# Two attentions taken by pairs of heads: scores on two row groups, V stationary on two column groups, the causal mask in the bias tile

**Profiler page.** How to read it: one execution, slowest core, us unless ns; L and a number is a source line. 1 busy time by engine, 2 the same in 40 slices (tenths; PEclk the granted TensorE clock), 3 DMA queues, 4 the chain that set the end, 5 groups by cost and what they waited for, 6 DMA issues and landing times. The chain is left out here.

```text
span 3180.2 us, 36619 instructions
## 1 busy us (share of the span) xinstructions
PE 3100.8 (98%) x14028; PEld 2517.4 (79%) x14028; DVE 1637.3 (51%) x2249; ACT 1107.7 (35%) x1432; POOL 111.1 (3%) x182
## 2 busy tenths in 40 slices
PE   6999989999999999999999999999999998999999
PEld 5888868888788887767788877777888877788887
DVE  7545565444653346643533345675544557655363
ACT  4322233222332223343432233353433336444242
POOL 0100001000000000000000000000000002000000
PEclk8999989999999999989999999999999999999999
DMA  7646416554453222311223222321332322223222
GB/s 282 221 152 191 162 51 227 172 172 132 140 184 99 93 93 67 102 45 37 87 95 100 94 91 80 121 92 61 98 99 86 106 85 82 86 86 99 99 89 76
DMA packets 99107, 360.52 MB, mean 113 GB/s; under 512 B 11040, under 2 KB 11424, under 8 KB 98992
## 3 DMA queue, kind: packets, MB, share of 16 engines
q1 hardware_dynamic: 76944, 277.08, 26.6%
q0 software_dynamic: 22048, 81.83, 8.0%
HBM read 356.74 MB, written 2.13 MB: 113 GB/s over the span
## 5 line engine op out<-in xcount | busy, mean ns | idle before, releaser
L660 DVE TENSOR_TENSOR wl<-raw,wh 128x1024 fp32r<-128x1024 f32 x501 | 612.3, 1230 | 1062.6 <-ACT wh L376 1061.3
L1168 PE MATMUL PS<-HH,wh 128*128 128x512 f32 x2488 | 982.9, 395 | 16.5 <-issue 5.6
L1168 PE MATMUL PS<-HL,wh 128*128 128x512 f32 x2488 | 971.5, 390 | 0.0
L1168 PE MATMUL PS<-HH,wl 128*128 128x512 f32 x2488 | 971.3, 390 | 0.0
L376 ACT ACTIVATE wh<-raw 128x1024 fp32r<-128x1024 f32 x501 | 523.9, 1055 | 1243.6 <-PE PS L1168 1185.9
L1168 PEld LDWEIGHTS PS<-HH,wh 128*128 128x128 f32 x2488 | 468.8, 188 | 121.1 <-issue 11.7
L1168 PEld LDWEIGHTS PS<-HL,wh 128*128 128x128 f32 x2488 | 469.2, 189 | 102.6 <-issue 5.7
L1168 PEld LDWEIGHTS PS<-HH,wl 128*128 128x128 f32 x2488 | 469.0, 189 | 98.2
L1168 PE MATMUL PS<-AH,wh 128*128 128x512 f32 x848 | 330.2, 389 | 4.5 <-DVEq L1094 3.2
L1168 PE MATMUL PS<-AH,wl 128*128 128x512 f32 x848 | 330.0, 389 | 0.0
L1168 PE MATMUL PS<-AL,wh 128*128 128x512 f32 x848 | 330.0, 389 | 0.0
(11 more groups left out here) (220 smaller groups left out, 2871.5 us busy)
## 6 DMA issues: line engine op xcount, KB each, us to landing
raw<-in_stream SPq DMA_DIRECT2D x501, 512.0 KB, 3.4
acc<-in_stream POOLq DMA_DIRECT2D x86, 512.0 KB, 4.7
piece<-in_stream POOLq DMA_DIRECT2D x42, 512.0 KB, 4.6
TB<-in_alibi POOLq DMA_DIRECT2D x16, 640.0 KB, 4.2
arena<-in_stream SPq DMA_DIRECT2D x16, 512.0 KB, 11.8
TB<-negcum POOLq DMA_DIRECT2D x16, 256.0 KB, 3.6
arena<-in_x SPq DMA_DIRECT2D x1, 2048.0 KB, 11.2
out<-acc SPq DMA_DIRECT2D x1, 1024.0 KB, 4.2
```

The source lines that it names most:

```text
L660: TT(wl[:, r, :], raw[:, r, :], wh[:, r, :].bitcast(F32), ALU.subtract).then_inc(lo_done, 1)
L1168: mm = MM(PS[g % 2][:, j, :], l, x, start=(first and i == 0), stop=(last and i == 2))
```

**Starting point.**

| | before |
|---|---|
| median of 3 runs | 3175.31 us (3174.5 to 3180.17) |
| profiled execution | 3182.08 us, span 3180.2 us |
| TensorE matmuls busy | 3100.8 us (98%) |
| VectorE busy | 1637.3 us (51%) |
| ScalarE busy | 1107.7 us (35%) |
| GpSimd busy | 111.1 us (3%) |
| mean granted TensorE clock | 0.985 |
| first attention, TensorE's first score matmul of head 1 to the first matmul of the projection | 1355.24 to 1483.52 us |
| second attention, the same | 2051.94 to 2158.35 us |

**Computes.**

```python
# fox_attention, per head h and block of 128 queries
s = einsum('bhqd,bhkd->bhqk', q, k[:kv_end]) + cum_f[q] - cum_f[k]
p = softmax(where(mask, s, -inf));  o = einsum('bhqk,bhkd->bhqd', p, v)
# hybrid, heads A: softmax over log(count(dist)) - slope*dist + q.k
# hybrid, heads B (differential)
s = einsum('bqhce,bkhce->bhcqk', qs, kf) * (E ** -0.5)
s = where(dist >= 0, s - sl * dist, NEG_INF);  p = softmax(s, axis=-1)
attn = p[:, :, 0] - lam * p[:, :, 1]
o = einsum('bhqk,bkhe->bqhe', attn, vf)          # then rms_norm over 128
y = concat([oa, ob]) @ w_out
```

**Change tried.** Both attentions go by pairs of heads. The scores of a pair alternate between partitions 0 to 63 and 64 to 127 of Q and K and go to separate banks. For `fox` and the dilated heads V (64 columns) becomes the stationary operand, on columns 0 to 63 for one head and 64 to 127 for the other, and the transposed probabilities stream through it, so that the output of a pair has the head channels on the partitions; `turn_pair` is gone for these. The row sums' reciprocals are broadcast over partitions by 8 float32 matmuls for each pair, ScalarE copies the output and VectorE multiplies. The mask matmul goes: GpSimd adds the mask to the diagonal blocks of the bias tile, which is now loaded in four pieces for each head of `fox`. For the differential heads VectorE combines the two probability maps of a pair before the transposes, so that one map of ten blocks is transposed and multiplied with V, and ScalarE takes the sums of squares. Score tiles move to another buffer and hold two pairs; the bias tile holds four heads. The diff is cut to the new code (added lines); what it replaces stands in the kernel above.

```diff
@@ -30,7 +30,16 @@
...
+ROUNDS = ((0, 2), (3,), (1,))
+BLOCKS = [(kt, qt) for kt in range(4) for qt in range(kt, 4)]
+KT_AT = (0, 4, 7, 9)
+T_PLAIN = ((4, True), (5, False), (6, False), (7, True), (4, False))
+T_COMBINED = ((4, True), (5, True), (6, False))
+COMBINED = 4
...
-        SP_ = sb("SP_", [128, 2, 1280])
-        PTS = sb("PTS", [128, 10, 128])
-        TB = sb("TB", [128, 2, 1280])
+        PTS = sb("PTS", [128, 20, 128])
+        TBa = sb("TBa", [128, 2, 1280])
+        TBb = sb("TBb", [128, 1280])
...
-        OT = acc[:, 0, 0:1024].rearrange("p (s q w) -> p s q w", s=2, q=4)
-        OTMP = acc[:, 0, 1024:1536].rearrange("p (q w) -> p q w", q=4)
+        accf = acc[:, :, :].rearrange("p a c -> p (a c)")
+        SP_ = accf[:, 0:5120].rearrange("p (s c) -> p s c", s=4)
+        OT = accf[:, 5120:6144].rearrange("p (s q w) -> p s q w", s=2, q=4)
+        OT_flat = lambda pair: OT[:, pair % 2, :, :].rearrange("p q w -> p (q w)")
+        TB = [TBb[:, :], piece[:, 0:1280], TBa[:, 0, :], TBa[:, 1, :]]
+        SQ_JUNK = piece[:, 1280:1536].bitcast(BF16).rearrange("p (q w) -> p q w", q=4)
...
+        def plain(fox, i):
+            return fox or i < COMBINED
+        def before(pair, a, b):
+            n = PAIRS + COMBINED
+            return a * min(pair, n) + b * max(pair - n, 0)
+        def t_rounds(fox, i):
+            return T_PLAIN if plain(fox, i) else T_COMBINED
...
+                    for i in range(PAIRS):
+                        pair = st["a"] // 2 + i
+                        if pair >= 2:
+                            pl.wait_ge(s_ready, 8 * (pair - 1))
+                        if i == 1:
+                            pl.wait_ge(qk_done, 2 * st["q"])
+                        for u in range(2):
+                            h, slot = 2 * i + u, 2 * (pair % 2) + u
+                            if st["fox"]:
+                                for qt in range(4):
+                                    w = 128 * (qt + 1)
+                                    pl.dma_start(TB[slot][:, SEG[qt]:SEG[qt + 1]],
+                                                 negcum[h:h + 1, 0:w].broadcast_to((128, w))).then_inc(bias_in[slot], 16)
+                            else:
+                                table = h if h < 8 else 8 + (h - 8) // 2
+                                pl.dma_start(TB[slot], A["alibi"][table, :, :]).then_inc(bias_in[slot], 16)
+                        for u in range(2) if st["fox"] else ():
+                            slot = 2 * (pair % 2) + u
+                            pl.wait_ge(bias_in[slot], 64 * (i // 2 + 1))
+                            for qt in range(4):
+                                diagonal = TB[slot][:, SEG[qt + 1] - 128:SEG[qt + 1]]
+                                ins = pl.tensor_tensor(diagonal, diagonal, maskf[:, :], ALU.add)
+                            ins.then_inc(bias_masked, 1)
...
+            def pair_exp(pair, i, rounds):
+                n = 0
+                for rnd, qts in enumerate(ROUNDS):
+                    for u in range(2):
+                        for qt in qts:
+                            n += 1
+                            if rnd not in rounds:
+                                continue
+                            slot = 2 * (pair % 2) + u
+                            act.wait_ge(s_ready, 8 * pair + n)
+                            if n == 1 and pair >= 2:
+                                act.wait_ge(rz_ready, pair - 1)
+                            seg = SP_[:, slot, SEG[qt]:SEG[qt + 1]]
+                            F(seg, seg, ACT.Exp, bias=NM[:, slot, qt:qt + 1], scale=-1.0,
+                              accum_out=Z[:, slot, qt:qt + 1]).then_inc(p_ready, 1)
...
-                    head_exp(st["a"], 0)
+                    pair_exp(st["a"] // 2, 0, (0, 1, 2))
...
+                    p0, fox = st["a"] // 2, st["fox"]
+                    for i in range(PAIRS + (2 if fox else 3)):
+                        if 1 <= i < PAIRS:
+                            pair_exp(p0 + i, i, (0, 1))
+                        if 2 <= i <= PAIRS + 1 and plain(fox, i - 2):
+                            act.wait_ge(pv_done, p0 + i - 1)
+                            F(OT_flat(p0 + i - 2), attend_bank(6, g), ACT.Copy).then_inc(o_copied, 1)
+                        if 1 <= i <= PAIRS:
+                            b = p0 + i - 1
+                            if b >= 1:
+                                act.wait_ge(pv_done, b)
+                            m = 0
+                            for r, (bank, mine) in enumerate(t_rounds(fox, i - 1)):
+                                n = min(4, 10 * (1 + plain(fox, i - 1)) - m)
+                                if mine:
+                                    act.wait_ge(tr_done, before(b, 5, 3) + r + 1)
+                                    F(PTS[:, m:m + n, :], attend_bank(bank, g)[:, 0:128 * n], ACT.Copy).then_inc(pt_act, 1)
+                                m += n
+                        if 1 <= i < PAIRS:
+                            pair_exp(p0 + i, i, (2,))
+                        if 2 <= i <= PAIRS + 1:
+                            b = p0 + i - 2
+                            act.wait_ge(pv_read, b + 1)
+                            if plain(fox, i - 2):
+                                F(HH[:, i - 2, :], OT_flat(b), ACT.Copy).then_inc(o_hi, 1)
+                            else:
+                                for qt in range(4):
+                                    F(SQ_JUNK[:, qt, :], OT[:, b % 2, qt, :], ACT.Square, accum_out=SZ[:, b % 2, qt:qt + 1])\
+                                        .then_inc(sub_summed, 1)
+                        if 3 <= i and not plain(fox, i - 3):
+                            act.wait_ge(o_turned, i - 3 - COMBINED + 1)
+                            F(HH[:, i - 3, :], attend_bank(i - 3 - COMBINED, g), ACT.Copy, scale=gains[:, 6:7])\
+                                .then_inc(o_hi, 1)
...
+            def pair_scores(pair, i, fox, g, rounds):
+                if 0 in rounds and i >= 2:
+                    dve.wait_ge(tr_done, before(pair - 1, 5, 3))
+                for rnd, qts in enumerate(ROUNDS):
+                    for u in range(2) if rnd in rounds else ():
+                        slot = 2 * (pair % 2) + u
+                        if rnd == 0 and fox:
+                            dve.wait_ge(bias_masked, 2 * pair + u + 1)
+                        elif rnd == 0:
+                            dve.wait_ge(bias_in[slot], 64 * 4 + 16 * (i // 2 + 1))
+                        dve.wait_ge(score_done, 6 * pair + 2 * rnd + u + 1)
+                        for qt in qts:
+                            w, o = 128 * (qt + 1), (128 if qt == 2 else 0)
+                            nc.vector.tensor_tensor_reduce(
+                                SP_[:, slot, SEG[qt]:SEG[qt + 1]], attend_bank(u + 2 * (rnd == 1), g)[:, o:o + w],
+                                TB[slot][:, SEG[qt]:SEG[qt + 1]], -1.0, 3e38,
+                                ALU.add, ALU.min, NM[:, slot, qt:qt + 1]).then_inc(s_ready, 1)
+            def pair_sums(pair, i, fox):
+                slot = 2 * (pair % 2)
+                dve.wait_ge(p_ready, 8 * pair + 8)
+                if plain(fox, i):
+                    nc.vector.reciprocal(rz[:, slot:slot + 2, :], Z[:, slot:slot + 2, :]).then_inc(rz_ready, 1)
+                    return
+                link(nc.vector.reciprocal(rz[:, slot:slot + 2, :], Z[:, slot:slot + 2, :]))
+                link(TS(rz[:, slot + 1, :], rz[:, slot + 1, :], lam[:, 5:6], None, ALU.mult))
+                TT(rz[:, slot + 1, :], rz[:, slot + 1, :], Z[:, slot, :], ALU.mult).then_inc(rz_ready, 1)
+                dve.wait_ge(rz_ready, pair + 1)
+                for qt in (3, 2, 1, 0):
+                    first, second = (SP_[:, slot + u, SEG[qt]:SEG[qt + 1]] for u in range(2))
+                    STT(first, second, rz[:, slot + 1, qt:qt + 1], first, ALU.mult, ALU.add).then_inc(combined, 1)
...
+                    p0, fox = st["a"] // 2, st["fox"]
+                    for i in range(PAIRS + (2 if fox else 3)):
+                        if 1 <= i < PAIRS:
+                            pair_scores(p0 + i, i, fox, g, (0, 1))
+                        if 3 <= i and not plain(fox, i - 3):
+                            b = p0 + i - 3
+                            ot, sums = OT[:, b % 2, :, :], SZ[:, b % 2, :]
+                            dve.wait_ge(sub_summed, 4 * (i - 3 - COMBINED + 1))
+                            link(TS(st4[:, 4, :], sums, 1.0 / 128, EPS, ALU.mult, ALU.add))
                             rsqrt(st4[:, 3, :], st4[:, 4, :], st4[:, 5, :])
                             TT(ot, ot, st4[:, 3, :].unsqueeze(2).broadcast_to((128, 4, 128)), ALU.mult)\
                                 .then_inc(sub_normed, 1)
+                        if 1 <= i <= PAIRS:
+                            pair_sums(p0 + i - 1, i - 1, fox)
+                        if 2 <= i <= PAIRS + 1:
+                            b = p0 + i - 2
```

(171 more changed lines are left out.)

22 lines of the change are left out of this document (2 added, 20 removed).

**Outcome.** The edit saved 1.1% of the run time.

The changed kernel takes 3140.61 us (median; 3139.65 to 3141.48), the kernel before 3174.9 us: 34.3 us less, ratio 0.9891 with a 95% interval of 0.9874 to 0.9908. The profiled span fell from 3180.2 to 3139.6 us, 40.6 us. The profiled execution of the kernel before (3182.08 us) was 7.2 us over its median, that of the kernel after (3141.48 us) 0.9 us over its own; that is the difference between 40.6 and 34.3.

What follows compares the result with a forecast made beforehand. TensorE was taken to bound the attentions. Savings of 30 us (first attention), 10 (plain half of the second) and 8 (differential pairs) sum to 48, less a few for filling and draining: 3132 us, range 3105 to 3166.

Steps and rivals of the forecast that it cites:

- Row and column groups side by side: Both attentions, TensorE: a pair's scores fall from 4.7 to about 2.4 us; product with V about 2.4 instead of 4.5.
- Period of a plain pair in the second attention: Plain half of the second attention: 9.5 us a pair against about 12.2, with no engine hiding the handoffs.
- forecast 10: Plain half of the second attention: shorter pairs save 10 us in all.
- forecast 8: Differential pairs of the second attention: transposes swapped for vector work, 2 us saved on each against about 14, 8 in all.
- Period of a pair in the first attention: First attention: 10 to 10.5 us a pair against 14.26, with TensorE needing about 8 us.
- close to that too: GpSimd's eight loads and eight mask additions a pair come close to the 7 to 8 us of the other engines.
- The mask matmuls, 18 us "whatever else happens": First attention, TensorE: dropping the masks is worth 1.1 us a head, 18 us over 16 heads, regardless of the rest.
- Gain of the first attention: First attention as a whole: shorter pairs, 10 to 10.5 us against 14.26, save 30 us.
- The lower clock as the way to a slower kernel: TensorE, partly idle with half the array used, gets clock 0.5: 16 us a pair, kernel near 3195 us; slower 0.08.
- Filling: Both attentions: filling and draining cost a few us back from the 48 us sum.

**Why the prediction was right in its main line, and where it missed.**

**The main cause.** TensorE bounded both attentions before, and with pairs of heads on row and column groups that run side by side its work for a plain pair falls from 12.1 us, or 14.26 with masks, to some 8.3: this gives the measured gain. The new place of the mask gives much of it back. With the mask left on TensorE and everything else changed the kernel took 3112.47 us, 62.4 us under the kernel before; moving the mask to GpSimd takes this back to 3140.61 us. So the part on pairs, groups and the differential heads is worth some 62 us and the part on the mask costs 28. How the 62 us divide among row groups, column groups and the differential heads was not measured apart.

**Row and column groups side by side: right.** The forecast was 2.4 us for a pair's scores, 2.4 for its product with V and 0.9 for the broadcasts; the trace has 2.57, 2.20 and 0.97. One head alone took 2.35 us for its scores before, so that two heads took 4.7 us. The Trainium skill says in "TensorEngine Tiling (Array Packing)", Key Properties, that different tiles can load weights and multiply in parallel; the trace agrees, 2.57 us for two heads against 4.7, in float32 too. With the V matmuls of one head all before those of the other, the block of V and broadcasts took 4.73 us instead of 3.17.

**Period of a plain pair in the second attention: right.** 9.5 us was forecast, with handoffs that no engine hides; it is 9.1 us, 0.81 of it a wait between the transposes until VectorE has read the output of the pair before. Without the groups the pair had taken 12.1 us. The second attention gained 22.6 us against the 18 forecast: 15.4 up to the first differential product with V (60.4 us before, 45.0 after, forecast 10) and 7.2 behind it (46.0 and 38.8, forecast 8). But 6.5 of the 15.4 us are clock: in the profiled execution of the kernel before TensorE stood at 0.50 for some 14 us at the start of this attention. In a profile of the same kernel without the mask matmuls of the first attention, whose second attention is the same code, the clock was 1.00 throughout and this part took 53.9 us. Against that the gain is 8.9 us, and 16.1 for the whole second attention.

**Period of a pair in the first attention: the step that failed.** 10 to 10.5 us was forecast, with GpSimd "close to that too". It is 14.8 us, no shorter than the 14.26 of before. GpSimd's cycle of load issue 4.25, wait 4.13, additions 2.13, wait 2.17, additions 1.68 adds up to 14.4 us. The forecast counted its loads and additions, which come to 4.25 and 3.81 us, and left out that GpSimd stands still, about 6.3 us, until each tile has landed, and issues no further load meanwhile. With the additions alone left out, and all eight loads kept, the steady pair fell from 14.8 to 9.7 us, the stage from 106.4 to 76.4 us and the kernel to 3109.12 us. So the limit is GpSimd adding in order behind its own loads, not the loads. The lower clock is not it either: with only the order of the V matmuls changed, the steady pairs had a clock of 0.94 instead of 0.80 and took the same 14.8 us. Whether another order on GpSimd (the next pair's loads ahead of the additions) would do was not run.

**The mask matmuls, 18 us "whatever else happens": the reasoning failed.** In the old order they did cost about this: the kernel before without them took 3143.45 us, 32 us less, but its first attention also ran at a clock of 0.98 against 0.87, which by an estimate (time by mean clock) is half of what that stage gained. Whether leaving out the masks caused the better clock is open, as the second attention, without masks in both, had it too. But the two savings don't add. Once the pairs left TensorE waiting for handoffs, the masks of a pair (1.16 us) fitted into the waits: 9.2 us a pair with them, against 9.7 without masks on any engine, where the small loads also run. The changed kernel takes 3112.47 us with them on TensorE and 3109.12 without any mask, 3.4 us for all. The same is seen in the V matmuls: with those of one head all before those of the other, the block was longer by 1.56 us and the pair by 0.57.

**Gain of the first attention: near in size by luck.** It gained 21.9 us where 30 was forecast by shorter pairs, and yet the steady pairs gained nothing. The stage is filled and emptied faster: its bias tiles are loaded ahead for the first two pairs, so that pair 2 starts 7.25 us after pair 1 and pair 3 another 10.5 us later, then come four pairs of 14.8 us, and 29.6 us for the rest. The kernel before took 14.26 us a pair at full clock and more at its start, where the clock stood at 0.50 from about 1358 to 1375 us; in the changed kernel it is back at 1.00 from 1362 us. None of this was in the forecast.

**The lower clock as the way to a slower kernel: not seen at that size.** The forecast named a TensorE that idles in each pair, is granted 0.50 throughout and takes 16 us a pair, 3195 us in all. The clock did fall where TensorE waited, behind GpSimd's additions, for VectorE: its mean was 0.80 over the steady pairs, and 1.00 over the same pairs once the additions were out. It never stayed at the lower level, and at 0.94 with the same waits a pair was no shorter, so that it cost the steady pairs nothing that the traces show.

**Filling: a cost that was called a few microseconds.** At both attentions TensorE now stands still for 4.36 us ahead of pair 1, where it stood for 1.38 us before: 3 us twice. These are VectorE's rows there, in the changed kernel:

```profile
1350.09 0.42 DVE L878 CUSTOM_DVE_ANT_0 acc<-PS,TBb 128x256 f32<-128x256 f32 x1 [9.84 <-PE PS L1331]
...
1352.63 3.50 DVE L724 TENSOR_TENSOR wl<-raw,wh 128x1024 fp32r<-128x1024 f32 x3 [1.77 <-ACT wh L415]
1356.05 1.22 DVE L1077 COPY arena<-PS 128x1024 f32<-128x1024 f32 x1
```

The last round of the first pair's scores is issued late in the projection, VectorE waits 9.84 us for it, and the three weight splits that it owes stand ahead of the copy of V that releases the PSUM banks. The wait is 4.36 us in the kernel without GpSimd's additions too, so that it is not GpSimd's. That VectorE's order is the cause is read from these rows alone; no run here changed it.

**In sum**, 43 us were forecast (48 in the stages, less a few for filling and draining) and 34.3 measured by the medians. In the profiles the stages gave 44.5 us and the rest of the kernel took back 3.9 (6 for the two waits ahead of the attentions, 2 won elsewhere), which is the 40.6 us of span. The profiled execution of the kernel before lay 7.2 us over its median and that of the kernel after 0.9, which is the rest. The first attention missed its forecast by 8 us. The second seemed to make up for 5 of it, but 6.5 us of its gain were the clock of that one execution. So the total came out near although the period of the larger attention was wrong by 4 to 5 us a pair: the forecast had the work of TensorE right and was lucky in the rest.

**What to carry to other kernels.**

When a cost is moved from the engine that bounds a stage to an idle one, write down the other engine's whole cycle in program order, with the waits for its own loads in it, and compare that with the new period and not with the old one: GpSimd's 14.4 us a pair is about the old 14.26 us, and far above the 9.1 us that the same change made possible. A saving on the bounding engine is only worth its size while this engine still bounds; two changes for the same path are to be priced together and, where possible, measured apart, as one of them may be better left out. An engine that both issues loads and computes on what they bring can serialise the two: here GpSimd stood still for 6.3 of its 14.4 us.

**What the runs showed of the hardware.**

Float32 matmuls on 64 rows, alternating between the two row groups, take 1.93 us for 2 x 1024 columns, about half of one behind the other. The mask matmuls on all 128 rows between matmuls on 64 rows cost 1.13 us a head before, 0.28 us for each of the four. Behind the matmuls of a pair, two of them take 0.21 us from start to start, and the eight of a pair cost 1.16 us with what the scores around them lose, against 2.26 for two heads in the old order. The Trainium skill says in "TensorEngine Tiling (Array Packing)", Key Properties, that a change of tiling mode drains TensorE. The old order changed it eight times a head. The trace agrees in so far as four masks from start to start are 0.53 of the 1.13 us and the rest is that the scores between them take longer; the drain alone was not measured. The additions of a 128x128 float32 tile on GpSimd take 0.42 us each, 1.68 us for four.

The granted clock stayed at 0.50 while TensorE's rows show no gap, which was not forecast. In the kernel before it fell some 2 us behind a wait of 1.38 us and stayed at 0.50 for some 17 us at the start of the first attention, and in the same way for some 14 us in the second. In a profile of the same kernel without the mask matmuls it was at 0.50 for 3 us in the first and not at all in the second, behind the same wait of 1.38 us. What decides between the two was not found.
